# The last SwiGLU's down projection takes its last 512 tokens as 384 and 128, and the last 128 are finished by operations over eight chunks at once

## The diff under test

The last down projection walks over four blocks: tokens 0 to 511, 512 to 1023, 1024 to 1407 (384 tokens) and 1408 to 1535 (128 tokens). `cols` and `width` give a block's tokens, and the statistics take as many columns; nothing else changes for the other three SwiGLU blocks. During the groups of the 128 tokens the block of 384 is normalised, one chunk per group from group 1 on, in a buffer of its own. For the 128 tokens ScalarE copies every chunk, with its offset added, into one buffer LT of eight chunks by 128 tokens. Behind the last matmul VectorE subtracts the mean from all eight chunks in one operation, multiplies by the reciprocal deviation in two (four chunks each), and scale and bias are applied per chunk, by ScalarE for five chunks and by VectorE for three. Two stores of four chunks each take the result out. The cut diff leaves out where `[:, 0:w]` and `self.cols(sub, tb)` are put into the statistics, the sums and the normalisation.

```diff
+GROUPS_LAST = [(c, tb) for tb in range(4) for c in range(KC)]
...
-        self.TN = [[self.view(go + o + 16384 + 2048 * i, (TB,), F32) for i in range(3)] for o in (0, 2 * 22528)]
+        self.TN = [[self.view(go + o + 16384 + 2048 * i, (TB,), F32) for i in range(3)] for o in (0, 2 * 22528, 22528)]
...
+        self.LT = self.view(go + 16384, (KC, 128), F32)
...
+    def cols(self, sub, tb):
+
+        if sub == 5 and tb >= 2:
+            return slice(1024, 1408) if tb == 2 else slice(1408, T)
+        return slice(tb * TB, (tb + 1) * TB)
+
+    def width(self, sub, tb):
+        cols = self.cols(sub, tb)
+        return cols.stop - cols.start
+
+    def groups(self, f):
+        return GROUPS_LAST if f == 3 else GROUPS
...
     def act_ln_stat(self, e, sub, tb, c):
-        src = self.X[:, c, tb * TB:(tb + 1) * TB]
+        src = self.X[:, c, self.cols(sub, tb)]
+        w = self.width(sub, tb)
         bias = 0.0 if sub in ('conv', 0) else self.offset(sub, c)
         if sub in SUB_OF_FFN:
             e.wait_ge(*self.resid.at((sub, c, tb)))
@@ -454,11 +474,13 @@
                 pass
             elif c == 0:
                 e.wait_ge(*self.filled.at(('ssq', sub - 1, 2, KC - 1)))
-            e.activation(out=self.XB[c % 2], in_=src, func=AF.Square, bias=bias).then_inc(*self.ln_sq.up((sub, tb, c)))
+            e.activation(out=self.XB[c % 2][:, 0:w], in_=src, func=AF.Square, bias=bias).then_inc(*self.ln_sq.up((sub, tb, c)))
             if c == KC - 1:
                 if tb:
                     e.wait_ge(*self.filled.at(('sum', sub, tb - 1, c)))
-                e.activation(out=self.XB[4], in_=src, func=AF.Copy).then_inc(*self.ln_cast.up((sub, tb, c)))
+                e.activation(out=self.XB[4][:, 0:w], in_=src, func=AF.Copy).then_inc(*self.ln_cast.up((sub, tb, c)))
+            if (sub, tb) == (5, 3):
+                e.activation(out=self.LT[:, c, :], in_=src, func=AF.Identity, bias=bias, scale=1.0).then_inc(*self.last_in.up(c))
...
     def ln_tile(self, sub, tb, c):
+        if (sub, tb) == (5, 2):
+            return self.TN[2][c % 3][:, 0:384]
         return self.TN[0 if sub in SUB_OF_FFN and tb < 2 else 1][c % 3]
...
+        h = self.cols(sub, tb).start - min(tb, 2) * TB
+        w = self.width(sub, tb)
         for j in range(NJ):
             if c == 0:
-                e.wait_ge(*self.glu.at((f, j, tb)))
-            o = e.matmul(self.ps[b], lhsT=self.WC[c][:, j, :], rhs=self.G[:, tb, j, :], start=j == 0, stop=j == NJ - 1)
+                e.wait_ge(*self.glu.at((f, j, min(tb, 2))))
+            o = e.matmul(self.ps[b][:, 0:w], lhsT=self.WC[c][:, j, :], rhs=self.G[:, min(tb, 2), j, h:h + w], start=j == 0, stop=j == NJ - 1)
         o.then_inc(*self.filled.up(('y', sub, c, tb)))
...
-        for n, (c, tb) in enumerate(GROUPS):
+        for n, (c, tb) in enumerate(self.groups(f)):
             self.pe_down(e, f, c, tb)
             if n:
-                self.pe_ln_stat(e, sub, GROUPS[n - 1][1], GROUPS[n - 1][0])
+                self.pe_ln_stat(e, sub, self.groups(f)[n - 1][1], self.groups(f)[n - 1][0])
...
-        for c, tb in GROUPS:
+        for c, tb in self.groups(f):
             self.act_ln_stat(e, sub, tb, c)
-            if tb:
+            if tb == 3:
+                if c:
+                    self.act_ln_out(e, sub, 2, c - 1)
+                else:
+                    self.act_ln_std(e, sub, 2)
+            elif tb:
                 self.act_ln_part(e, sub, tb - 1, c)
...
-        for n, (c, tb) in enumerate(GROUPS):
+        for n, (c, tb) in enumerate(self.groups(f)):
             self.dve_resid(e, sub, c, tb)
-            if tb:
+            if tb == 3:
+                if c:
+                    self.dve_ln_norm(e, sub, 2, c - 1)
+                else:
+                    self.dve_ln_var(e, sub, 2)
+            elif tb:
                 self.dve_ln_part(e, sub, tb - 1, c)
...
     def pe_last(self, e):
-        self.pe_ln_stat(e, 5, 2, KC - 1)
+        self.pe_ln_stat(e, 5, 3, KC - 1)
+
+    LAST_ACT, LAST_DVE = (0, 1, 2, 4, 5), (3, 6, 7)
 
     def act_last(self, e):
-        for n in range(5):
-            self.act_ln_part(e, 5, 2, n)
+        self.act_ln_out(e, 5, 2, KC - 1)
+        self.act_ln_std(e, 5, 3)
+        for c in self.LAST_ACT:
+            e.wait_ge(*self.last_norm.at(c // 4))
+            e.activation(out=self.X[:, c, self.cols(5, 3)], in_=self.LT[:, c, :], func=AF.Identity, scale=self.vcol(CO_LNG + 40 + c),
+                         bias=self.vcol(CO_LNB + 40 + c)).then_inc(*self.ln_out.up((5, 3, c)))
 
     def dve_last(self, e):
-        for n in range(5):
-            self.dve_ln_part(e, 5, 2, n)
+        self.dve_ln_norm(e, 5, 2, KC - 1)
+        self.dve_ln_var(e, 5, 3)
+        mean, std = self.ln_rows(5, 3)
+        e.wait_ge(*self.last_in.at(KC - 1))
+        e.tensor_tensor(out=self.LT, in0=self.LT, in1=mean.unsqueeze(1).to_broadcast([128, KC, 128]), op=ALU.subtract).then_inc(*self.ln_cent.up((5, 3)))
+        e.wait_ge(*self.ln_rstd.at((5, 3)))
+        e.wait_ge(*self.ln_cent.at((5, 3)))
+        for half in range(2):
+            t = self.LT[:, 4 * half:4 * half + 4, :]
+            e.tensor_tensor(out=t, in0=t, in1=std.unsqueeze(1).to_broadcast([128, 4, 128]), op=ALU.mult).then_inc(*self.last_norm.up(half))
+        for c in self.LAST_DVE:
+            e.wait_ge(*self.last_norm.at(c // 4))
+            e.tensor_scalar(out=self.X[:, c, self.cols(5, 3)], in0=self.LT[:, c, :], scalar1=self.vcol(CO_LNG + 40 + c), scalar2=self.vcol(CO_LNB + 40 + c),
+                            op0=ALU.mult, op1=ALU.add).then_inc(*self.last_out.up(c))
 
     def sp_store(self, e):
         for c, tb in GROUPS:
-            sl = slice(tb * TB, (tb + 1) * TB)
+            sl = self.cols(5, tb)
             e.wait_ge(*self.ln_out.at((5, tb, c)))
             e.dma_start(out=self.dr['yT'][c * 128:(c + 1) * 128, sl], in_=self.X[:, c, sl]).then_inc(*self.y_out.up((c, tb), 16))
-        e.wait_ge(*self.y_out.at((KC - 1, 2)))
+        sl = self.cols(5, 3)
+        for half in range(2):
+            e.wait_ge(*self.ln_out.at((5, 3, (2, 5)[half])))
+            e.wait_ge(*self.last_out.at((3, 7)[half]))
+            e.dma_start(out=self.dr['yT'][half * 512:(half + 1) * 512, sl].rearrange("(k p) t -> p k t", p=128),
+                        in_=self.X[:, 4 * half:4 * half + 4, sl]).then_inc(*self.y_out.up(half, 16))
+        e.wait_ge(*self.y_out.at(1))
```

More of the change, by code:

```diff
@@ L289, in signals @@
         self.qr_cos, self.qr_sin, self.qr_done = s('qr_cos'), s('qr_sin'), s('qr_done')
+        self.last_in, self.last_norm, self.last_out = s('last_in'), s('last_norm'), s('last_out')
         self.neg_max, self.inv_sum, self.o_done = s('neg_max'), s('inv_sum'), s('o_done')
@@ L475, in pool_ln_sum @@
             return
-        xs = self.X[:, c, tb * TB:(tb + 1) * TB]
-        x0 = self.X[:, 0, tb * TB:(tb + 1) * TB]
+        xs = self.X[:, c, self.cols(sub, tb)]
+        x0 = self.X[:, 0, self.cols(sub, tb)]
+        w = self.width(sub, tb)
+        sum_x, sum_sq = self.ACC[0][:, 0:w], self.ACC[1][:, 0:w]
         e.wait_ge(*self.resid.at((sub, c, tb)))
@@ L482, in pool_ln_sum @@
             e.wait_ge(*self.sum_x.at((sub, tb, c - 1)))
-        e.tensor_tensor(out=self.XB[2] if c == 6 else self.ACC[0], in0=x0 if c == 1 else self.ACC[0], in1=xs,
+        e.tensor_tensor(out=self.XB[2][:, 0:w] if c == 6 else sum_x, in0=x0 if c == 1 else sum_x, in1=xs,
                         op=ALU.add).then_inc(*self.sum_x.up((sub, tb, c)))
@@ L487, in pool_ln_sum @@
             e.wait_ge(*self.sum_sq.at((sub, tb, c - 1)))
-        e.tensor_tensor(out=self.XB[3] if c == 6 else self.ACC[1], in0=self.XB[0] if c == 1 else self.ACC[1], in1=self.XB[c % 2],
+        e.tensor_tensor(out=self.XB[3][:, 0:w] if c == 6 else sum_sq, in0=self.XB[0][:, 0:w] if c == 1 else sum_sq, in1=self.XB[c % 2][:, 0:w],
                         op=ALU.add).then_inc(*self.sum_sq.up((sub, tb, c)))
@@ L502, in pe_ln_stat @@
             e.wait_ge(*self.sum_x.at((sub, tb, 6)))
-            e.matmul(self.ps[5], lhsT=self.ONES, rhs=self.XB[2], start=True, stop=False)
+            e.matmul(self.ps[5][:, 0:w], lhsT=self.ONES, rhs=self.XB[2][:, 0:w], start=True, stop=False)
             e.wait_ge(*self.sum_sq.at((sub, tb, 6)))
-            e.matmul(self.ps[6], lhsT=self.ONES, rhs=self.XB[3], start=True, stop=False)
+            e.matmul(self.ps[6][:, 0:w], lhsT=self.ONES, rhs=self.XB[3][:, 0:w], start=True, stop=False)
         i = 2 if ffn else self.xb[(sub, tb, c)]
@@ L508, in pe_ln_stat @@
         e.wait_ge(*(self.conv_cast if sub == 'conv' else self.ln_cast).at((sub, tb, c)))
-        e.matmul(self.ps[self.bank[('sum', sub, tb)]], lhsT=self.ONES, rhs=self.XB[2 * i], start=first, stop=c == last).then_inc(*self.filled.up(('sum', sub, tb, c)))
+        e.matmul(self.ps[self.bank[('sum', sub, tb)]][:, 0:w], lhsT=self.ONES, rhs=self.XB[2 * i][:, 0:w], start=first, stop=c == last).then_inc(*self.filled.up(('sum', sub, tb, c)))
```

(18 more changed lines are left out.)

## The program it belongs to

```python
D_MODEL = 1024
D_FF = 2816

def layer_norm(x, g, b):
    xf = x.astype(jnp.float32)
    mu = jnp.mean(xf, -1, keepdims=True)
    var = jnp.mean(jnp.square(xf - mu), -1, keepdims=True)
    return ((xf - mu) * lax.rsqrt(var + LN_EPS)).astype(x.dtype) * g + b

def swiglu(x, w1, w3, w2):
    return (jax.nn.silu(x @ w1) * (x @ w3)) @ w2

def ffn_sub(x, shift, scale, gate, g, b, w1, w3, w2):
    h = modulate(x, shift, scale)
    return layer_norm(ALPHA * x + 0.5 * gate * swiglu(h, w1, w3, w2), g, b)

# end of the last layer
xp = ffn_sub(xp, mp[6], mp[7], mp[8], ln_g[i, 2], ln_b[i, 2], ffn_w1[i, 1], ffn_w3[i, 1], ffn_w2[i, 1])
xs = ffn_sub(xs, ms[6], ms[7], ms[8], ln_g[i, 2], ln_b[i, 2], ffn_w1[i, 1], ffn_w3[i, 1], ffn_w2[i, 1])
```

## Where the time went without the edit

| What | us |
|---|---|
| Median of three runs | 2033.18 |
| The profiled execution: its own time | 2032.91 |
| Its span on the slowest core | 2031.4 |
| Spans of the eight cores | 2027.4 to 2031.4 |
| TensorE busy | 1881.1 (93%) |
| VectorE busy | 906.8 (45%) |
| ScalarE busy | 724.7 (36%) |
| GpSimd busy | 330.0 (16%) |
| TensorE busy from 1970 to 2008 us | 38.0 of 38.0, granted clock 1.00 |
| TensorE busy from 2008 to 2032 us | 2.66 of 24.0 |

### Profiler output for the unedited kernel

The page is one execution under the profiler, slowest core; times in us unless marked ns, Lnnn a source line. Parts: engine busy times, 40 slices in busy tenths (PEclk is TensorE's granted clock), DMA queues, the critical chain, the costliest instruction groups (busy, mean ns, idle before and its releaser), DMA issues.

```text
span 2031.4 us, 30326 instructions; the slowest of 8 cores (2027.4 to 2031.4 us)
## 1 busy us (share of the span) xinstructions
PE 1881.1 (93%) x10796; PEld 890.9 (44%) x10796; DVE 906.8 (45%) x1373; ACT 724.7 (36%) x1121; POOL 330.0 (16%) x383
## 2 busy tenths in 40 slices
PE   2999999998699999999999999888888799999995
PEld 1444444444244444444444444334444444444442
DVE  1222226778675222256322216746666565212157
ACT  1223113244774111134211113566666574111133
POOL 1110024700101101244000024300000000000233
PEclk9999999999899999999999999999999999999998
DMA  9977663830245755607332310556666852322112
GB/s 181 203 117 112 105 106 65 130 64 2 36 79 81 113 96 85 110 17 115 55 50 39 57 29 1 90 105 117 118 120 121 130 91 40 65 39 52 34 42 83
DMA packets 161537, 167.46 MB, mean 82 GB/s; under 512 B 126248, under 2 KB 126956, under 8 KB 161136
## 3 DMA queue, kind: packets, MB, share of 16 engines
q0 software_dynamic: 31424, 119.35, 35.9%
q1 hardware_dynamic: 129968, 46.17, 10.9%
HBM read 245.97 MB, written 8.26 MB: 125 GB/s over the span
## 4 chain that ended last, share of the span: by engine, by line
PE 79%; DVE 7%; issue 5%; ACT 4%; DMA 4%; SPq 0%; POOL 0%; DVEq 0%; ACTq 0%; POOLq 0%
PE ps L712 45%; PE ps L724 21%; DVE big L1569 2%; DMA big<-w 2%; PE ps L1505 1%; PE ps L860 1%; PE ps L365 1%; PE ps L1449 1%; PE ps L1450 1%; PE ps L1253 1%; PE ps L918 1%; DMA big<-big 1%; PE ps L872 1%; DVE big L558 1%; DMA big<-w_ada 1%
## 5 line engine op out<-in xcount | busy, mean ns | idle before, releaser
L712 PE MATMUL ps<-big 128*128 128x512 bf16 x4224 | 918.7, 380 | 2.6 <-DMA big<-w 2.2
L712 PEld LDWEIGHTS ps<-big 128*128 128x128 bf16 x4224 | 412.2, 98 | 498.0 <-issue 6.5
L773 DVE TENSOR_TENSOR big<-ps,big 128x512 bf16<-128x512 f32 x264 | 182.3, 691 | 665.2 <-PE ps L712 650.8
L724 PE MATMUL ps<-big 128*128 128x512 bf16 x2112 | 459.1, 379 | 0.0
L751 ACT ACTIVATE big<-ps 128x512 f32<-128x512 f32 x264 | 157.3, 596 | 673.2 <-PE ps L712 672.9
L724 PEld LDWEIGHTS ps<-big 128*128 128x128 bf16 x2112 | 205.8, 98 | 246.9
L645 DVE SCALAR_TENSOR_TENSOR big<-ps,big 128x512 f32<-128x512 f32 x144 | 107.5, 748 | 229.0 <-PE ps L724 198.5
L696 POOL DMA_DIRECT2D big<-w x88 | 47.3, 546 | 747.4 <-PE ps L712 306.2
L457 ACT ACTIVATE big<-big 128x512 bf16<-128x512 f32 x96 | 67.0, 698 | 229.5 <-DVE big L645 198.5
L572 DVE SCALAR_TENSOR_TENSOR big<-big 128x512 f32<-128x512 f32 x144 | 133.5, 927 | 24.3 <-ACT big L538 10.8
L1569 DVE TENSOR_REDUCE big<-ps 128x1 f32<-128x1536 f32 x64 | 112.4, 1756 | 61.5 <-PE ps L1450 61.4
(11 more groups left out here) (157 smaller groups left out, 1331.4 us busy)
## 6 DMA issues: line engine op xcount, KB each, us to landing
big<-w POOLq DMA_DIRECT2D x88, 512.0 KB, 7.5
big<-w_ada POOLq DMA_DIRECT2D x72, 512.0 KB, 9.6
big<-w POOLq DMA_DIRECT2D x32, 704.0 KB, 7.5
big<-xT SPq DMA_DIRECT2D x6, 1024.0 KB, 15.6
yT<-big SPq DMA_DIRECT2D x24, 256.0 KB, 2.0
big<-cp_w_in POOLq DMA_DIRECT2D x6, 512.0 KB, 13.8
big<-cp_w_out POOLq DMA_DIRECT2D x4, 512.0 KB, 16.4
big<-w_o POOLq DMA_DIRECT2D x4, 512.0 KB, 12.4
```

What stands on the lines that cost most here:

```text
L712: o = e.matmul(self.ps[b[m]], lhsT=self.WJ[j % NSLOT][:, m, k, :], rhs=self.H[:, k, sl], start=k == 0, stop=k == KC - 1)
L724: o = e.matmul(self.ps[b], lhsT=self.WC[c][:, j, :], rhs=self.G[:, tb, j, :], start=j == 0, stop=j == NJ - 1)
L773: e.tensor_tensor(out=self.G[:, tb, j, :], in0=self.ps[self.bank[('up', f, j, tb, 1)]], in1=self.TA[self.ta[('up', f, j, tb)]], op=ALU.mul ...
```

## Forecast, written ahead of the run

TensorE bounds the kernel until the last matmul at 2009.65 us, with a 21.75 us tail behind it. From the 384-token block's start, the end moves from 59.8 to 55.5 us; 4.0 us gain after allowance gives 2029.2 us, range 2026.4 to 2031.8.

## On the chip

Run time stayed within half a per cent, down by 0.37%.

| | before | after |
|---|---|---|
| Median of 11 runs each, us | 2033.64 | 2028.37 |
| Ratio, 95% interval | | 0.9963 (0.9948 to 0.9978) |
| Profiled execution, its own time, us | 2032.91 | 2028.89 |
| Its span on the slowest core, us | 2031.4 | 2026.5 |
| From the last residual of tokens 512 to 1023 to the end, us, mean of the 8 cores | 60.49 | 54.97 |

The kernel is faster. The ratio applied to the 2033.18 us of before gives 2025.7 us; the medians differ by 5.3 us. Two values of before that stay in the ratio, 2041.02 and 2045.54 us, pull it to the 7 us side and make its interval wide (4.5 to 10.6 us); without these two the averages differ by 5.2 us.

What follows compares the result with a forecast made beforehand.

Steps and rivals of the forecast that it cites:

- The end of the kernel before: Old kernel's end, counted from the start of the block of 384 tokens: 59.8 us later.
- GpSimd's sums of the 384 done: GpSimd's sums for the 384-token block end at 31.5 us from that block's start.
- One of the last groups on VectorE: Each 128-token group: residual 0.3, 384-column pair 1.15, about 0.45 for GpSimd; 1.9 us, where TensorE needs 1.2.
- Last residual done: VectorE's last residual of the 128 tokens is done 45.9 us from the start of the 384-token block.
- Last norm of 384 columns done: VectorE's last 384-column norm ends 48.3 us from the start of the 384-token block.
- From there to the end: Finish of the 128 tokens: variance 1.1 us, centring 1.2, two scalings 1.3, three short operations 0.9, store 2.6.
- The end with the change: New kernel's end, 55.5 us from the start of the 384-token block: 4.3 us sooner.
- GpSimd's price in the last groups: In the 128-token groups, GpSimd costs VectorE about 0.45 us per group.
- The allowance: Whole kernel: some allowance for gaps lowers the forecast gain from 4.3 us to 4.0.
- Splitting cost TensorE almost nothing: Last down projection: TensorE alone needs about 28.5 us for 384 and 9.7 for 128 columns, no price for the split.
- TensorE waits for GpSimd's sums: Step from the 384-token to the 128-token block: TensorE waits about 2 us for GpSimd's sums.
- the way to a slower kernel: Last groups: GpSimd's sums hold VectorE, 3 us per group, repeated operands run at half rate; 2035 us. Slower by over 0.2%: 0.05.

## Looking back

### Why the prediction fell short of the gain

**The outcome and its main cause.** The kernel became 5.5 us faster in the trace (5.3 us by the medians, ratio 0.9963) because the serial finish behind the last residual works on 128 columns and no longer on 512. The finish shrank from 21.7 us to 10.8 us, and 5.3 us of that were paid back ahead of it, more than half of them because VectorE, which adds the residuals and does the 384-column norms between them, ends 3.1 us behind TensorE. The split alone, with the 128 tokens finished chunk by chunk, brought 3.6 us (56.9 us in place of 60.5 from the last residual of tokens 512 to 1023 to the end; ratio of the times 0.9984, 0.9972 to 0.9995), since a chunk's pair of VectorE operations starts every 0.72 us instead of every 1.52. The operations over eight chunks added 1.9 us on top; put on the undivided block of 512 tokens they brought only 0.45 us.

**What was forecast.** 2029.2 us, 4.0 us faster, with about even chances for more and for less than 0.2%. The direction was right and the size too small: 2028.37 us as a median lies inside the range of 2026.4 to 2031.8 us, 2025.7 us by the ratio lies just below it.

**The terms, counted from the start of the block of 384 tokens** (measured on one core, from the last residual operation of the block before, which starts 0.1 us behind the first matmul of the new block):

| Step | forecast, us | measured, us |
|---|---|---|
| The end of the kernel before | 59.8 | 60.5 |
| Norms of the block before done | 27 | 27.2 |
| GpSimd's sums of the 384 done | 31.5 | 31.6 |
| Root of the 384 done | 35.5 | 35.8 |
| One of the last groups on VectorE | 1.9 | 1.52 |
| Last residual done | 45.9 | 44.5 |
| Last norm of 384 columns done | 48.3 | 47.0 |
| From there to the end | 7.2 | 8.0 |
| The end with the change | 55.5 | 55.0 |

**The step that failed first: where the old end stands.** The forecast set its zero 59.8 us before the old end. The last residual operation of the second block, from which the new kernel was measured, starts 60.5 us before it: 0.7 us of gain were not counted. The forecast does not work its 59.8 us out, but the 38.0 us that it has for the block's 176 matmuls and the 21.75 us behind them make just this sum. Four matmuls with the matrix of ones, for the statistics of the block before, stand among the 176 as well and take 0.87 us. On the chain of the kernel before:

```profile
1975.53 0.21 PE ps L503
...
1976.18 0.22 PE ps L511
1976.40 33.25 PE ps L724 x154
```

**The step that failed in the mechanism: GpSimd's price in the last groups.** The forecast gave each of the last groups 0.45 us for GpSimd and named no row for the size; the only price that it had read was that of long additions, beside which an operation of 0.75 us takes 1.6 us in the groups of 512. In the groups of 128 nothing was paid. VectorE's 384-column operations take 0.60 to 0.63 us there, a group 1.52 us, and the last residual came 1.4 us sooner than forecast. With one more GpSimd addition of 384 columns per group the same VectorE operations took up to 1.00 us and a group 1.72 us in the mean. A 384-column VectorE operation that starts during an addition ends no sooner than about 0.42 us behind it (2013.52 against 2013.10 us with the longer additions), and beside an addition of 128 columns it ends there anyway (2012.71 against 2012.29 us with the change). The price is thus not proportional to GpSimd's work; it is what is left of the addition when VectorE needs the port, and it falls to nothing for short ones. The Trainium skill, page "SBUF — State Buffer", section "Who interferes with whom", says that contention comes only from the port pair that VectorE and GpSimd share, an exclusive lock, and that a VectorE instruction with two SBUF inputs contends with a GpSimd instruction that reads SBUF, one with at most one such input not. The trace agrees: the norms' operations, with two inputs in SBUF, take 1.00 us beside a long addition against 0.61 with GpSimd idle, and the residual operation, with one of its inputs in PSUM, takes 0.34 us in both cases.

**The finish was sized 0.8 us too short.** Variance (1.1 us), centring over 1,024 elements (1.22 us) and the two scalings (1.29 us) came as forecast; one scaling over 512 elements takes 0.69 us, as a plain VectorE operation on 512 columns does, so the operand repeated over the chunks costs nothing. But ScalarE's five chunks end 1.5 us behind the scalings, not the 0.9 us given for the short operations, and the store takes 2.9 us from the last arithmetic, not 2.6. ScalarE starts behind the first scaling and then takes a chunk every 0.39 us, evenly, the last from 2023.16 to 2023.64:

```profile
2021.60 0.49 ACT L1658 ACTIVATE big<-big 128x128 f32<-128x128 f32 x1 [1.12 <-DVE big L1671]
...
2022.39 0.48 ACT L1658 ACTIVATE big<-big 128x128 f32<-128x128 f32 x1
...
2022.77 0.48 ACT L1658 ACTIVATE big<-big 128x128 f32<-128x128 f32 x1
...
2023.16 0.48 ACT L1658 ACTIVATE big<-big 128x128 f32<-128x128 f32 x1
```

VectorE does its three chunks 0.26 us apart and is done at 2022.87, 0.77 us before ScalarE. So it is ScalarE's share of five chunks that sets the end; another division was not tried.

**Two misses against each other.** The last groups came 1.4 us sooner than forecast and the finish took 0.8 us more. That the end with the change lies only 0.5 us from the forecast is in part luck.

**The allowance.** Another 0.3 us were taken off the forecast gain "for gaps". The sum is 0.7 (the old end) + 0.5 (55.5 against 55.0) + 0.3 = 1.5 us, the difference between 4.0 and 5.5.

**What held.** Splitting cost TensorE almost nothing: 128-column matmuls start 0.056 us apart and 384-column ones 0.164 apart, weight loads hidden, which makes 176 x (0.164 + 0.056) = 38.7 us for the 16 groups against 38.0 for the 8 of 512. VectorE paces the groups of both blocks, TensorE waits for GpSimd's sums at the step from one block to the other (0.31 and 0.55 us at its two sums, though 2 us were forecast), and the way to a slower kernel, 3 us per group and repeated operands at half rate, did not open.

### What to carry to other kernels

Where statistics over all chunks hold the last block's finish back until the last matmul, a narrow last block pays as long as the engine that normalises can do the wider block's work during the narrow one: add up the finish at the new width and what the new pace costs ahead of it, and count old and new from the same event of the trace. A collision of two engines on a shared port is not priced in proportion to the work: look for what is left of the other's operation at the moment the port is needed. Joining operations over chunks pays for narrow blocks (1.9 us at 128 columns), but at 512 columns it brought 0.45 us: the trace shows the last four chunks ready before their stores are issued, and the last store landing 5.2 us behind the last operation.

### What the runs showed of the hardware that was not expected

- A GpSimd addition of 128 columns (0.60 to 0.64 us beside VectorE) delays a VectorE operation of 384 columns with two inputs in SBUF by nothing, and one of 384 columns (1.14 to 1.20 us) by 0.3 to 0.4 us. With VectorE idle an addition of 128 columns takes 0.42 us, so there it is GpSimd's operation that gets longer:

```profile
2020.83 0.42 POOL L515 TENSOR_TENSOR big<-big 128x128 bf16<-128x128 f32 x1
```

- Where four stores of 256 KB were ready together, SyncE's queue issued them 0.47, 0.70 and 0.49 us apart, and the last one landed 5.2 us after the last operation. Where the chunks came 1.52 us apart, it was 2.4 us.
